# A routing chain rewritten: transposes ahead of the last projection tile, slot counts by products, unused products, and the token scale moved behind the expert products

### Which function is being tuned?

```python
def rmsnorm(x, g):
    xf = x.astype(jnp.float32)
    y = xf * lax.rsqrt(jnp.mean(xf * xf, axis=-1, keepdims=True) + EPS)
    return (y * g.astype(jnp.float32)).astype(x.dtype)

def expert_choice_moe(h, w_router, w_gate, w_up, w_down):
    b, s, d = h.shape
    cap = max(1, CAPACITY_FACTOR * s // N_EXPERTS)        # 64
    aff = jax.nn.softmax((h @ w_router).astype(jnp.float32), axis=-1)
    gates, idx = lax.top_k(jnp.swapaxes(aff, 1, 2), cap)
    xg = jax.vmap(lambda hb, ib: hb[ib])(h, idx)
    a = jax.nn.silu(jnp.einsum("becd,edf->becf", xg, w_gate)) * jnp.einsum("becd,edf->becf", xg, w_up)
    yo = jnp.einsum("becf,efd->becd", a, w_down) * gates[..., None].astype(h.dtype)
    return jax.vmap(lambda ib, vb: jnp.zeros((s, d), vb.dtype).at[ib.reshape(-1)].add(vb.reshape(-1, d)))(idx, yo)

# in the first block:
x = x + memory_cross_attention(...)                       # its output projection is "mem_out"
x = x + expert_choice_moe(rmsnorm(x, norm_moe_g[l]), w_router[l], w_exp_gate[l], w_exp_up[l], w_exp_down[l])
```

### Which lines change?

- The transposes of HF for features 0 to 511 go ahead of projection tile 6, those for features 512 to 767 between tiles 6 and 7, with the logits of features 0 to 895 and the first part of the token sums. Behind tile 7 stay the logits of its features, the second part of the sums and the last eight transposes. The order of the copies on ScalarE and of the low parts on VectorE follows this.
- The eight rounds read the transposed softmax out of PSUM in the first round; the copy ahead of them goes.
- Mask, scan and multiplication over 16 x 512 are replaced: the values left after the rounds are transposed to token-major, compared with zero there (`picked`, 128 x 64), and counted by four products with a triangular matrix `tri` and with ones; one multiplication then gives `pos`.
- TensorE runs products whose result nothing reads: 42 beside the rounds, 2 and 4 beside the steps behind them.
- The copies out of the gather are not scaled any more; the token's 1/root is the scale of the gate's Silu activation and a factor of the up product. In the first pair the products that make this scale (`scales`) and the transposes of OH (`slot_turn`) go behind the second expert step. Transposes and expert steps wait for one half of the gathered features at a time.

```diff
--- before.py
+++ after.py
@@ -473,6 +476,16 @@
         def up_banks(p):
             return bank[2:4] if p % 2 == 0 else bank[0:2]
 
+        def tk_part(h, n):
+
+            if n < 4:
+                return h[:, n, 0:S]
+            tt, c = 2 * (n % 2), S + 256 * (n // 2 - 2)
+            return h[:, tt:tt + 2, c:c + 256]
+
+        def tk_view(o, n):
+            return o[:, :] if n < 4 else o[:, :].rearrange("p (a b) -> p a b", a=2)
+
         def sq_of(name):
             return sq_fin1 if name == "fin1" else sq
 
@@ -817,7 +830,7 @@
             mem_values(2)
             mem_values(3)
 
-            pe.wait_ge(router_in, 32)
+            pe.wait_ge(router_in, 48)
 
             def logits(ks):
                 for k in ks:
@@ -827,51 +840,100 @@
                                         w_router[:, k, :], start=(k == 0 and tt == 0), stop=(k == KT - 1 and tt == TT - 1))
                 return ins
 
-            def token_major(dh):
+            def token_major(k0, n, at):
+
+                per = 4 // n
+                for j in range(TT // per):
+                    o = tile((tk_lo_ready, at + j + 1))
+                    for i in range(4):
+                        tt = per * j + i // n
+                        ins = pe.transpose(o[:, i * P:(i + 1) * P], HF[:, k0 + i % n, tt * P:(tt + 1) * P], ident[:, :])
+                    mark(ins, ("tk", at + j))
+
+            n = NORMS.index("moe")
+
+            def token_sums(j):
+
                 for tt in range(TT):
-                    o = tile((tk_lo_ready, TT * dh + tt + 1))
-                    for i in range(4):
-                        ins = pe.transpose(o[:, i * P:(i + 1) * P], HF[:, 4 * dh + i, tt * P:(tt + 1) * P], ident[:, :])
-                    mark(ins, ("tk", tt, dh))
-
-            for i in range(4):
+                    ins = pe.matmul(bank[4][:, tt:tt + 1], sq[:, j, tt * P:(tt + 1) * P], ones[:, 0:1],
+                                    start=(j == 0 and tt == 0), stop=(j == 1 and tt == TT - 1))
+                return ins
+
+            for i in range(3):
                 dense_tiles(U0["mem_out"] + i, "mem_out", 2 * i, S, H, lambda m: (x_ready, 8 + m + 1),
                             ready=(mo_lo_ready, 0))
                 if i:
                     logits((2 * i - 2, 2 * i - 1))
-                if i == 3:
-                    token_major(0)
+            token_major(0, 4, 0)
+            w = unit(U0["mem_out"] + 3)
+            for i in range(2):
+                o = tile((x_ready, 8 + 6 + i + 1))
+                for k in range(KT):
+                    ins = mm3(o[:, :], [x[:, k, i * P:(i + 1) * P] for x in w], [x[:, k, :] for x in H], k == 0, k == KT - 1)
+                mark(ins, ("mem_out", 6 + i))
+                if i == 0:
+                    logits((4, 5))
+                    token_major(4, 2, 4)
+                    logits((6,))
+                    pe.wait_ge(std_ready, n)
+                    pe.wait_ge(acc_ready, 6 * n + 6)
+                    token_sums(0)
+            marks.at[("unit", U0["mem_out"] + 3)] = marks.at[("mem_out", 7)]
             marks.tile = bank[5]
-            mark(logits((6, 7)), "logits")
-
-            n = NORMS.index("moe")
-            pe.wait_ge(std_ready, n)
-            pe.wait_ge(acc_ready, 6 * n + 6)
+            mark(logits((7,)), "logits")
             pe.wait_ge(sq_ready, 8 * n + KT)
-            for tt in range(TT):
-                for j in range(2):
-                    ins = pe.matmul(bank[4][:, tt:tt + 1], sq[:, j, tt * P:(tt + 1) * P], ones[:, 0:1],
-                                    start=(j == 0), stop=(j == 1))
-            mark(ins, ("ss", n, KT - 1))
-            marks.banks[("ss", n, KT - 1)] = bank[4]
-            token_major(1)
+            marks.tile = bank[4]
+            mark(token_sums(1), ("ss", n, KT - 1))
+            token_major(6, 2, 6)
             pe.wait_ge(aff_ready, 1)
             marks.tile = bank[6]
             for tt in range(TT):
                 ins = pe.transpose(bank[6][0:EXPERTS, tt * P:(tt + 1) * P], aff[:, tt, :], ident[:, :])
             mark(ins, "aff_t")
-            pe.wait_ge(pos_t_ready, 2)
+            pe.wait_ge(tk_hi_ready, 4)
+
+            def busy(n):
+                for i in range(n):
+                    pe.matmul(bank[5][:, :], TK_hi[:, i % TT, 0:P], TK_hi[:, i % TT, 0:S], start=True, stop=True)
+
+            busy(BUSY)
+            pe.wait_ge(left_ready, 1)
             marks.tile = bank[7]
             for tt in range(TT):
                 ins = pe.transpose(bank[7][:, tt * EXPERTS:(tt + 1) * EXPERTS], aff_t[:, tt * P:(tt + 1) * P],
                                    ident[0:EXPERTS, 0:EXPERTS])
+            mark(ins, "left")
+            busy(2)
+            pe.wait_ge(picked_ready, 1)
+            marks.tile = bank[6]
+            pe.matmul(bank[6][:, 0:TT * EXPERTS], tri[:, :], picked[:, :, :].rearrange("p a b -> p (a b)"),
+                      start=True, stop=False)
+            for s in range(1, TT):
+                ins = pe.matmul(bank[6][:, s * EXPERTS:TT * EXPERTS], ones[:, :],
+                                picked[:, 0:TT - s, :].rearrange("p a b -> p (a b)"), start=False, stop=(s == TT - 1))
             mark(ins, "pos")
+            busy(4)
             flush()
 
+            def scales(p):
+
+                pe.wait_ge(affr_ready, 1)
+                if p >= 2:
+                    pe.wait_ge(x_ready, 8 * (p - 2) + 16 + KT)
+                for tt in range(TT):
+                    ins = pe.matmul(bank[6][:, 0:3], OH[:, tt, :].bitcast(F32), affr[:, tt, p, :],
+                                    start=(tt == 0), stop=(tt == TT - 1))
+                mark(ins, ("gs", p))
+
+            def slot_turn(p):
+
+                for tt in range(TT):
+                    ins = pe.transpose(bank[7][:, tt * P:(tt + 1) * P], OH[:, tt, :].bitcast(F32), ident[:, :])
+                mark(ins, ("ot", p))
+
             def route(p):
 
                 pe.wait_ge(oh_ready, p + 1)
-                pe.wait_ge(affr_ready, 1)
                 for half in range(2):
                     if p >= 2:
                         pe.wait_ge(x_ready, 8 * (p - 2) + 16 + 4 + half + 1)
@@ -880,20 +942,15 @@
                             ins = pe.matmul(bank[4 + half][:, :], OH[:, tt, :], part[:, tt, half * S:(half + 1) * S],
                                             start=(tt == 0 and part is TK_hi), stop=(tt == TT - 1 and part is TK_lo))
                     mark(ins, ("gather", p, half))
-                if p >= 2:
-                    pe.wait_ge(x_ready, 8 * (p - 2) + 16 + KT)
-                for tt in range(TT):
-                    ins = pe.matmul(bank[6][:, 0:3], OH[:, tt, :].bitcast(F32), affr[:, tt, p, :],
-                                    start=(tt == 0), stop=(tt == TT - 1))
-                mark(ins, ("gs", p))
-                for tt in range(TT):
-                    ins = pe.transpose(bank[7][:, tt * P:(tt + 1) * P], OH[:, tt, :].bitcast(F32), ident[:, :])
-                mark(ins, ("ot", p))
+                if p:
+                    scales(p)
+                if p:
+                    slot_turn(p)
 
             def feature_turn(p):
 
-                pe.wait_ge(xt_ready, 2 * p + 2)
                 for half in range(2):
+                    pe.wait_ge(xt_ready, 2 * p + half + 1)
                     for i in range(4):
                         q, j = 2 * half + i // 2, i % 2
                         ins = pe.transpose(bank[4 + half][:, i * P:(i + 1) * P],
@@ -945,11 +1002,14 @@
             route(0)
             feature_turn(0)
             for p in range(EPAIRS):
-                pe.wait_ge(xg_ready, 2 * p + 2)
                 if p:
                     pe.wait_ge(at_ready, 2 * p)
                 for q in range(4):
+                    pe.wait_ge(xg_ready, 2 * p + q // 2 + 1)
                     expert_step(p, 0, q, XG, gate_banks(p))
+                    if p == 0 and q == 1:
+                        scales(p)
+                        slot_turn(p)
                 if p:
                     pe.wait_ge(yo_lo_ready, 2 * p)
                 for q in range(4):
@@ -1376,27 +1436,27 @@
             mem_valued(3)
             for i in range(2):
                 split_hi(U0["mem_out"] + i + 2)
-            def token_major(dh, tts=range(TT)):
-                for tt in tts:
-                    o = done(act, ("tk", tt, dh))
-                    act.activation(TK_hi[:, tt, dh * S:(dh + 1) * S], o[:, :], ACT.Copy).then_inc(tk_hi_ready, 1)
-
-            squares("moe")
-            token_major(0)
+            def token_major(ns):
+                for n in ns:
+                    o = done(act, ("tk", n))
+                    act.activation(tk_part(TK_hi, n), tk_view(o, n), ACT.Copy).then_inc(tk_hi_ready, 1)
+
+            squares("moe", range(6))
+            token_major(range(4))
+            squares("moe", (6,))
+            token_major((4, 5))
+            squares("moe", (7,))
```

(91 more changed lines are left out.)

### What does the profiler show before the change?

How to read it: one execution, slowest core, us unless ns; L and a number is a source line. 1 busy time by engine, 2 the same in 40 slices (tenths; PEclk the granted TensorE clock), 3 DMA queues, 4 the chain that set the end, 5 groups by cost and what they waited for, 6 DMA issues and landing times.

```text
span 2015.7 us, 20711 instructions
## 1 busy us (share of the span) xinstructions
PE 1874.1 (93%) x8786; PEld 1327.8 (66%) x8786; DVE 843.7 (42%) x1089; ACT 553.9 (27%) x729; POOL 0.2 (0%) x4
## 2 busy tenths in 40 slices
PE   5999999999999969998999883999989999999997
PEld 4788766688898754443344432997868778787785
DVE  5544255524573450111111117255755654344445
ACT  4222344433353311111110004234323332213131
POOL 0000000000000000000000000000000000000000
PEclk9999999999999979999999997999978999999999
DMA  4323211042253077999999992222210223232321
GB/s 149 108 85 105 63 47 35 22 126 86 84 181 121 12 292 310 421 421 421 422 421 421 421 419 95 63 84 84 63 63 32 92 70 100 83 104 83 93 95 42
DMA packets 148211, 324.51 MB, mean 161 GB/s; under 512 B 8848, under 2 KB 118432, under 8 KB 123552
## 3 DMA queue, kind: packets, MB, share of 16 engines
q1 hardware_dynamic: 148128, 323.30, 43.2%
HBM read 321.18 MB, written 2.10 MB: 160 GB/s over the span
## 4 chain that ended last, share of the span: by engine, by line
PE 81%; DMA 8%; DVE 6%; ACT 2%; issue 1%; SPq 0%; DVEq 0%; ACTq 0%
PE bank L507 19%; PE bank L509 18%; PE bank L508 18%; PE bank L915 11%; DMA ew_b<-in_w_exp_up 3%; DMA ew_d<-in_w_exp_up 3%; PE bank L880 2%; PE bank L690 1%; PE bank L666 1%; DMA raw<-in_w_exp_up 1%; DMA ew_d<-in_w_exp_down 1%; PE bank L938 1%; DVE w_lo L1574 1%; ACT w_hi L1163 1%; PE bank L1054 1%
## 5 line engine op out<-in xcount | busy, mean ns | idle before, releaser
L507 PE MATMUL bank<-H_hi,w_hi 128*128 128x512 f32 (+1 forms) x896 | 351.3, 392 | 28.4 <-DVE H_lo L1574 25.8
L1574 DVE TENSOR_TENSOR w_lo<-raw,w_hi 128x2048 fp32r<-128x2048 f32 x107 | 244.9, 2291 | 274.1 <-ACT w_hi L1163 248.3
L508 PE MATMUL bank<-H_lo,w_hi 128*128 128x512 f32 (+1 forms) x896 | 345.1, 385 | 0.0
L509 PE MATMUL bank<-H_hi,w_lo 128*128 128x512 f32 (+1 forms) x896 | 345.0, 385 | 0.0
L507 PEld LDWEIGHTS bank<-H_hi,w_hi 128*128 128x128 f32 x896 | 171.2, 191 | 83.0 <-issue 34.1
L509 PEld LDWEIGHTS bank<-H_hi,w_lo 128*128 128x128 f32 x896 | 171.2, 191 | 36.1
L508 PEld LDWEIGHTS bank<-H_lo,w_hi 128*128 128x128 f32 x896 | 171.7, 192 | 34.8 <-issue 0.7
L1163 ACT ACTIVATE w_hi<-raw 128x2048 fp32r<-128x2048 f32 x77 | 146.7, 1907 | 120.2 <-PE bank L509 118.4
L507 PE MATMUL bank<-C_hi,w_hi 128*128 128x512 f32 x384 | 154.1, 401 | 6.8 <-DVE X L2156 6.8
L508 PE MATMUL bank<-C_lo,w_hi 128*128 128x512 f32 x384 | 152.4, 397 | 0.0
L509 PE MATMUL bank<-C_hi,w_lo 128*128 128x512 f32 x384 | 152.4, 397 | 0.0
(11 more groups left out here) (354 smaller groups left out, 2540.9 us busy)
## 6 DMA issues: line engine op xcount, KB each, us to landing
raw<-in_w_in SPq DMA_DIRECT2D x38, 1024.0 KB, 5.6
raw<-in_w_ff SPq DMA_DIRECT2D x32, 1024.0 KB, 5.4
ew_b<-in_w_exp_gate SPq DMA_DIRECT2D x16, 1024.0 KB, 26.3
ew_b<-in_w_exp_up SPq DMA_DIRECT2D x16, 1024.0 KB, 26.0
ew_c<-in_w_exp_up SPq DMA_DIRECT2D x16, 1024.0 KB, 26.9
ew_b<-in_w_exp_down SPq DMA_DIRECT2D x16, 1024.0 KB, 26.5
ew_c<-in_w_exp_gate SPq DMA_DIRECT2D x16, 1024.0 KB, 27.7
ew_c<-in_w_exp_down SPq DMA_DIRECT2D x16, 1024.0 KB, 27.6
```

Source lines behind the costliest of these rows:

```text
L507: pe.matmul(o, lhs[0], rhs[0], start=first, stop=False)
L508: pe.matmul(o, lhs[0], rhs[1], start=False, stop=False)
L509: return pe.matmul(o, lhs[1], rhs[0], start=False, stop=last)
L1574: return dve.tensor_tensor(out=dst, in0=src, in1=hi_part.bitcast(F32), op=ALU.subtract)
```

### How fast was the old version?

| | |
|---|---|
| time, median of 3 runs | 2018.92 us (2017.47 to 2018.96) |
| time of the profiled execution | 2017.52 us |
| span of its profile | 2015.7 us |
| TensorE products, weight loads (busy) | 1874.1 us, 1327.8 us |
| VectorE, ScalarE (busy) | 843.7 us, 553.9 us |
| DMA | 324.51 MB, mean 161 GB/s |
| mean granted TensorE clock | 0.969 |

### What was expected?

The chain from last projection tile to first expert product, where DMA engines stand still, was taken to set the end. Savings of 0.7, 1.9, 2.5 and 3.3 us sum to 8.4, less 0.4: 2018.9 - 8.0 gives 2011.0 us, range 2007.5 to 2015.0.

### Did it help?

About level: a run takes 0.35% less time than it did.

| | before | after |
|---|---|---|
| time, median of 7 runs each | 2019.5 us | 2012.0 us (2010.79 to 2014.51) |
| ratio, after to before | | 0.9965, 95% interval 0.9955 to 0.9975 |
| time of the profiled execution | 2017.52 us | 2012.0 us |
| span of its profile | 2015.7 us | 2010.2 us |

The kernel is faster by 0.35%, which is 7.1 us of 2019.5 (5.0 to 9.1 by the interval).

What follows compares the result with a forecast made beforehand.

Steps and rivals of the forecast that it cites:

- Changes inside the later expert pairs count for nothing: In the expert pairs after the first: changes there hide under the DMA and gain nothing.
- The copy ahead of the eight rounds of the maximum goes, 0.7 us: Between softmax and the rounds: dropping the copy there saves 0.7 us.
- The first gather at full clock, because unused products hold the clock up, 2.5 us: First gather: 6.36 us before against 3.85 in a later pair at full clock; 2.5 us go if the clock holds.
- From the gather to the first expert product, without the scale products and with the halves overlapped, 3.3 us: From the gather's end to the first expert product: 4.63 us become an estimated 1.3, so 3.3 us go.
- Scan, mask and multiplication replaced by products, 1.9 us: From the scan's start to the gather: 4.05 us become about 2.2 with the new steps, so 1.9 us go.
- 0.4 us taken off for unused products that run on behind the rounds: Behind the rounds: 0.4 us deducted from the gain for unused products still running when the rounds are done.
- Work moved ahead of the last projection tile only changes places and costs nothing: Around the last projection tile: moved work counted as nothing, since the softmax waits for that tile either way.
- The last projection tile at 1.2 GHz, named as part of the way to a slower end: Clock falls early: last tile slows by 5 us, 42 products end about 7 behind the rounds, about 2023 us; slower 0.06.

### Why was the prediction right, and which of its terms were wrong?

The kernel was forecast to win 8.0 us, to 2011.0 us (2018.9 less 8.0 is 2010.9), and won 7.1 by the ratio (0.9965, interval 0.9955 to 0.9975); the median is 2012.0 us. The main cause is the one that was given: the routing chain ahead of the first expert product became shorter, so that this product starts at 757.96 us in place of 763.92 in the profiled executions. The DMA engines, which stand still until the first expert step frees its slots and move 421 GB/s without a gap from then on, carried these 6.0 us to the last expert step (1204.66 us in place of 1210.68). In seven traces, of the two kernels and of five in which parts of the change were put back, taken out or varied, the first freed load is issued anywhere from 758.13 to 769.26 us, and the last expert step follows it by 442.87 to 443.15 us.

That the number came out so near is in part luck. By the traces the chain won 5.96 us and not 8.0: one cost of 1.96 us was put at nothing and one saving was 0.5 us too high, while 0.4 us were taken off for an overrun that did not come up. The interval of the measured gain, 5.0 to 9.1 us, holds both 6.0 and 8.0, so it is the traces and not the times that show the misses.

The terms, one by one, as the two traces have them (0.8 + 1.4 + 2.5 + 3.3 less 1.96 gives 6.0):

- **Changes inside the later expert pairs count for nothing**: right. With the token scale and its waits put back in all eight pairs, the last expert step followed the first freed load by 442.88 us, in the changed kernel by 443.01.
- **The copy ahead of the eight rounds of the maximum goes, 0.7 us**: right. From the last step of the softmax to the first maximum pass 1.34 us in place of 2.13.
- **The first gather at full clock, because unused products hold the clock up, 2.5 us**: right. It took 3.90 us at a granted clock of 1.00 in place of 6.36 us at 0.59. Without the unused products it took 6.24 us at 0.60, the whole path behind the rounds was 3.33 us longer, and the ratio to before went from 0.9965 to 0.9983 (2017.26 us), so these products carry about half of the gain.
- **From the gather to the first expert product, without the scale products and with the halves overlapped, 3.3 us**: right. The path went from 4.63 to 1.35 us. With the scale put back it took 4.91 us, and the ratio went to 0.9990 (2017.93 us); part of that loss is a second effect, the clock, which fell while TensorE was idle for 2.12 of these 4.91 us and made the first sixteen expert products 2.64 us longer.
- **Scan, mask and multiplication replaced by products, 1.9 us**: too high. From the end of the rounds to the gather 4.53 us became 3.14, so 1.4 us. The new steps took 0.9 us more than the 2.2 us that were estimated for them, as transposes, four products and two small steps of VectorE wait for one another. Up to 0.2 us of that are the two unused products among them: the compare was done at 750.32 us, the counts behind it began at 750.55. The forecast also counted from the scan's start and left out the mask ahead of it, 0.45 us that go too, or the miss would have been larger. No run put these steps back alone, so this term is read from the two traces.
- **0.4 us taken off for unused products that run on behind the rounds**: not needed in this execution, where they ended at 749.51 us and the rounds at 749.57. That is a coincidence of the clock: 42 of them took 12.23 us here, the first 5 us of it at 1.2 GHz, but 9.80 us in a run that started them at 2.4 GHz, and 54 of them took 14.06 us in one that started them at 1.2 GHz.
- **Work moved ahead of the last projection tile only changes places and costs nothing**: wrong, and the largest miss. The last tile ended 6.49 us later (the loads that wait for it are issued at 729.99 us in place of 723.50), and the last step of the softmax started 1.96 us later (736.33 in place of 734.37), so that the rounds started 1.17 us later although the copy ahead of them was gone. The moved work had been partly hidden: the transposes ran while ScalarE and VectorE prepared the squares and the softmax, and part of them stood behind the square root. Behind the tile there now stand those latencies: TensorE is idle for 1.3 us, and the token sums took 1.78 us at a granted clock of 0.52, against 1.03 us in a run in which it was 1.00 there. With the work put back behind the tile and all else as changed, the rounds started at 735.87 us, and with 54 unused products besides at 735.49. In the four traces that have the work ahead of the tile they started at 737.67 to 740.11 us, the changed kernel's own being the earliest.
- **The last projection tile at 1.2 GHz, named as part of the way to a slower end**: it happens, at a smaller price than the 5 us given. In three runs that share the order of the changed kernel up to that tile, but not in the changed kernel's own profile, the clock was at 0.50 when the tile began, and the tile ended 1.7 to 3.2 us later. The tile stands behind the small products that the change put ahead of it; that these made the clock fall is likely and not shown. In the three traces with the old order (that of before and the two with the work put back) the clock stayed at 1.00 through the last tile.

What stays open is how much the time would gain from the old order. It brought the rounds forward by about 2 us, but with 42 products the clock fell before the steps behind the rounds, with 54 they ran 1.7 us over, and the intervals of both ratios (0.9957 and 0.9954) overlap that of the changed kernel. How the 0.35% divides between executions with and without the slow last tile was not measured either.

### What carries over to other kernels?

Where a saturated stretch of transfers starts on a release, the issue of the first released load is the number to watch: here it carried every microsecond, of gain or loss, to the last expert step, to within 0.3 us. The gap ahead of it bounds what the chain can still give: with four of the eight rounds left out the ratio fell by another 0.30%, 6.0 us, and no gap was left. Work put ahead of a milestone (here the last projection tile) is free only if what follows the milestone had waited for that work; where the two had run side by side, moving it delays what follows, here by 1.96 us. A fixed number of unused products lasts for a different time at either clock: 54 that began at 1.2 GHz overran the rounds by 1.7 us, 42 that ran at 2.4 GHz ended 2.7 us early and the clock fell, so their length has to be read from the trace whenever the code ahead of it changes.

### What did the runs show of the hardware?

The clock fell while TensorE was busy without a pause. With the work ahead of the last tile, TensorE ran logits of 16 columns, transposes of 128 and token sums of one column from 719.8 to 724 us, 4.20 us busy of 4.20; in three of four traces with that order the clock was at 1.2 GHz behind it (granted 0.50), in one it stayed at 1.00. That such products stood there does not settle why. With the old order the same kinds of products ran behind the last tile without a pause from 723.3 to 730.4 us, and in all three traces the granted clock was 1.00 there; in the kernel before and in the one with the work put back it fell to 0.50 within the next 0.6 us, with TensorE still busy. In the run with the work put back and 54 unused products this stretch reads:

```profile
724.00:730.00 6.00, 6.00 (x57) 6.00 (x56) 3.89 (x8) 3.98 (x6) 0.00 (x0) 1.00 0.93 337
```

Why it fell where it did is not shown. Behind the fall ahead of the last tile, products of 512 columns started 0.43 us apart in place of 0.23. The Trainium skill, "TensorE: Matmul & The Clock Gate", section "Wait — 56ns, not 53.3ns?", gives 426.7 and 215.7 ns for the two levels; the trace agrees at 1.2 GHz and shows some 5 to 8% more at 2.4 GHz.

The table load between the square root and the exponential stands on the chain after the change, and it is all that the timeline shows of the switch:

```profile
734.00 0.26 ACT L1450 ACTIVATE std_t<-bank,vecs 128x4 f32<-128x4 f32 x1 [1.28 <-PE bank L858]
734.28 1.28 ACT L1452 ACT_TABLE_LOAD   x1
735.57 0.26 ACT L1452 ACTIVATE aff<-aff 128x64 f32<-128x64 f32 x1
```

The load starts 0.02 us behind the square root and the exponential 0.01 us behind the load. The Trainium skill, "ScalarE: Activation LUTs", section "What ACT_TABLE_LOAD costs", gives about 1283 ns for the load, which agrees, and 1380 ns more for a drain at every switch, which this trace does not show; the measurement decides.
